# A hybrid decoder step: choice, gates and gathered gelus at later dense tiles, V group ahead of the gates

**Trace summary.** One profiled execution on the slowest core, in us unless ns is written; L12 is line 12 of the kernel. 1 busy time (PEld: TensorE's weight loads), 2 busy tenths in 40 slices (PEclk: granted clock), 3 DMA queues, 4 the chain that ended last, 5 costly groups with the idle time before them and its releaser, 6 DMA issues. The chain is left out here.

```text
span 4135.9 us, 45120 instructions
## 1 busy us (share of the span) xinstructions
PE 3845.6 (93%) x16358; PEld 2909.2 (70%) x16358; DVE 2677.1 (65%) x5461; ACT 634.9 (15%) x1113; POOL 1667.2 (40%) x1942
## 2 busy tenths in 40 slices
PE   7998699998999998999999987999889999989997
PEld 6887578754556666888878875886555566578886
DVE  4744653499999973454567447435999999734544
ACT  1201510111113320000012025001111133100000
POOL 2432223323334454666434321332333344546662
PEclk9998899999999999999999988999999999999998
DMA  6977368968888998999879762887788899989995
GB/s 227 341 277 269 99 225 293 315 249 282 309 298 314 381 391 323 371 374 370 299 251 336 273 231 69 289 301 258 288 281 312 294 337 369 399 332 368 377 364 215
DMA packets 406352, 1235.63 MB, mean 299 GB/s; under 512 B 43936, under 2 KB 125952, under 8 KB 405488
## 3 DMA queue, kind: packets, MB, share of 16 engines
q0 software_dynamic: 205472, 703.21, 47.0%
q1 hardware_dynamic: 146736, 482.78, 32.2%
q10 hardware_dynamic: 53952, 47.19, 3.5%
HBM read 995.63 MB, written 237.39 MB: 298 GB/s over the span
## 5 line engine op out<-in xcount | busy, mean ns | idle before, releaser
L930 PE MATMUL PS<-hT,AR 128*128 128x392 f32 x4096 | 1388.0, 499 | 32.5 <-ACT AR L1191 28.4
L930 PEld LDWEIGHTS PS<-hT,AR 128*128 128x128 f32 x4096 | 784.4, 193 | 598.1 <-ACT AR L1191 29.0
L971 PE MATMUL PS<-AR 128*128 128x264 f32 x4096 | 922.8, 388 | 33.3 <-DMA AR<-v_tab 33.3
L971 PEld LDWEIGHTS PS<-AR 128*128 128x128 f32 x4096 | 781.7, 191 | 174.4 <-issue 25.3
L694 PE MATMUL PS<-hT,ring 128*128 128x260 f32 x3840 | 860.9, 387 | 16.0 <-DVE hT L1258 10.2
L694 PEld LDWEIGHTS PS<-hT,ring 128*128 128x128 f32 x3840 | 736.1, 192 | 133.9 <-issue 11.8
L613 POOL DMA_INDIRECT AR<-v_tab,AR x312 | 343.8, 1102 | 576.9 <-DVE AR L1644 513.1
L1280 DVE STREAM_TRANSPOSE AR<-AR 128x1024 f32<-128x1024 f32 x228 | 278.8, 1237 | 432.6 <-DMA AR<-u_tab 299.7
L1675 DVE TENSOR_TENSOR AR<-AR 128x264 f32<-128x264 f32 x256 | 93.9, 428 | 505.9 <-DMA AR<-hidden 505.9
L1644 DVE SCALAR_TENSOR_TENSOR AR<-AR 128x1024 f32<-128x1024 f32 x308 | 395.2, 1283 | 23.9 <-DMA AR<-v_tab,AR 6.6
L613 POOL DMA_INDIRECT ring<-v_tab,AR x200 | 224.9, 1125 | 410.3 <-DVE AR L1644 383.5
(11 more groups left out here) (257 smaller groups left out, 3179.0 us busy)
## 6 DMA issues: line engine op xcount, KB each, us to landing
AR<-u_tab SPq DMA_DIRECT2D x64, 2048.0 KB, 12.6
AR<-v_tab SPq DMA_DIRECT2D x64, 2048.0 KB, 12.4
AR<-u_tab POOLq DMA_DIRECT2D x248, 512.0 KB, 6.5
u_rows<-AR POOLq DMA_DIRECT2D x448, 256.0 KB, 6.2
ring<-w SPq DMA_DIRECT2D x152, 512.0 KB, 6.6
hidden<-AR SPq DMA_DIRECT2D x64, 784.0 KB, 14.9
gates<-AR ACTq DMA_DIRECT2D x12, 2816.0 KB, 33.9
AR<-gates SPq DMA_DIRECT2D x64, 528.0 KB, 13.9
```

The source lines that it names most:

```text
L930: last = mm(PS[:, i % 4, 0:SIDE], U[j % 2][:, e, k, :], hT[:, k, T - SIDE:T], start=(k == 0), stop=(k == KT - 1))
L971: last = mm(PS[:, d, 0:DENSE], V[b][:, e, d * 128:(d + 1) * 128], W[b][:, e, :], start=(i == 0 and e == 0), stop=(i == NTG - 1 and e == TG ...
```

**Old kernel.**

| | before |
|---|---|
| median of 3 runs | 4136.25 us |
| the profiled execution: time, span | 4137.7 us, 4135.9 us |
| mean granted TensorE clock | 0.963 of full speed |
| TensorE busy | 3845.6 us, 93% |
| VectorE busy | 2677.1 us, 65% |
| GpSimd busy | 1667.2 us, 40% |
| ScalarE busy | 634.9 us, 15% |
| DMA, mean over the span | 299 GB/s |
| L930, products with u_tab | 1388.0 us, 4096 matmul passes (16 for a product) |
| L971, products with v_tab | 922.8 us, 4096 passes |

**Task.**

```python
def block(xb):
    q = (xb @ wq).reshape(tb, PEER_HEADS, 2, PEER_HALF)
    s = jnp.einsum('thcn,hckn->thck', q, keys).astype(jnp.float32)
    s_top, i_top = lax.top_k(s, PEER_TOPK)                       # 16 of 128, for each half
    cand = s_top[:, :, 0, :, None] + s_top[:, :, 1, None, :]
    cidx = i_top[:, :, 0, :, None] * PEER_KEYS + i_top[:, :, 1, None, :]
    sc, sel = lax.top_k(cand.reshape(tb, PEER_HEADS, PEER_TOPK * PEER_TOPK), PEER_TOPK)
    idx = jnp.take_along_axis(cidx.reshape(...), sel, axis=-1)
    gate = jax.nn.softmax(sc, axis=-1).reshape(tb, PEER_HEADS * PEER_TOPK)
    act = jax.nn.gelu(jnp.einsum('td,ted->te', xb, u_tab[idx]), approximate=False)
    return jnp.einsum('te,ted->td', gate * act, v_tab[idx])      # u_tab, v_tab: 16384 x 1024
```

**Patch.** The functions from slot to dense tile move by about eight tiles and get other slopes, the first exponentials and the quads come eight and ten tiles later, and the gathered gelus are met two tiles after `tile_of` instead of three. Six of the 40 tiles that were transposed ahead of the first choice are transposed inside it, one after every fourth step. `FIRST_IN` is group 30 instead of 29, so that the load of V group 0 stands ahead of the first gates in SyncE's order, and that of V group 1 behind them.

```diff
--- before.py
+++ after.py
@@ -57,6 +57,7 @@
 TURNS_BY_TILE = (2, 2, 2, 2, 9, 1, 1, 1)
 TURN_ONE = TURN_SAMPLE + TURN_CHUNK
 TURN_TWO = 2
+TURN_LAST = 6
 ONES = TURN_ONE - TURN_TWO
 ONE_AT, LATE_AT = TURN_IN, TURN_IN + TURN_ONE
 
@@ -71,10 +72,10 @@
 def tile_of(s):
 
     if s < 65:
-        return int(7 + 1.06 * s)
+        return int(15.5 + 1.096 * s)
     if s < 109:
-        return int(76 + 0.75 * (s - 65))
-    return int(109 + 0.484 * (s - 109))
+        return int(89 + 0.75 * (s - 65))
+    return int(122 + 0.25 * (s - 109))
 
 
 def tile_of_piece(p):
@@ -82,10 +83,10 @@
     return tile_of(2 * p / 9)
 
 
-EXP_AT = {6: 0} | {tile_of_piece((m - 1) * STEPS + 62) + 1: m for m in range(1, NBLK)}
+EXP_AT = {14: 0} | {tile_of_piece((m - 1) * STEPS + 62) + 1: m for m in range(1, NBLK)}
 TURN_AT = {tile_of_piece(m * STEPS) + 3: m for m in range(1, ND + 1)}
-GELU_AT = {g: tile_of(2 * g + 1) + 3 for g in range(SLOTS // 2)}
-QUADS_FROM = 80
+GELU_AT = {g: tile_of(2 * g + 1) + 2 for g in range(SLOTS // 2)}
+QUADS_FROM = 90
 
 
 def quads_after(i):
@@ -93,7 +94,7 @@
     return range(max(i - QUADS_FROM, 0) * 2, min(max(i + 1 - QUADS_FROM, 0) * 2, NQ))
 
 
-FIRST_IN = NTG - 3
+FIRST_IN = NTG - 2
 
 
 def sums_due(n):
@@ -1531,7 +1532,8 @@
                 own.restart()
                 norm(2 * l + 1, col[:, C_N2:C_N2 + 8])
 
-                for r in range(turned, turned + TURN_QUERY):
+                turned += TURN_QUERY - TURN_LAST
+                for r in range(turned - TURN_QUERY + TURN_LAST, turned):
                     turn_late(r)
                 own.restart()
                 dve.wait_ge(st_p, 32 * (l + 1))
@@ -1653,6 +1655,8 @@
 
                 for step in range(STEPS):
                     choose(0, step)
+                    if step % 4 == 3 and step < 4 * TURN_LAST:
+                        turn_late(turned + step // 4)
                 dve.wait_ge(x_cp, l + 1)
                 done = 0
                 for s in range(SLOTS + LAG):
```

**Effect.** Change in run time: -0.88%.

The changed kernel took 4096.47 us (median of 5 runs, 4093.85 to 4103.7) against 4136.25 us before. The ratio is 0.9912, with a 95% interval of 0.9894 to 0.9931: faster by 0.9%, or about 36 us.

What follows compares the result with a forecast made beforehand. The slowest of V, VectorE's gathered rows and the gates was to bound the results' start, with the gates last: store, loads, then gating. Starting near 1574 instead of 1589 us saves 15 us a layer, 30 in all: 4107 us, range 4086 to 4130.

Steps and rivals of the forecast that it cites:

- the main sum: Start of the results in each layer: at 1574 us instead of 1589, 15 us a layer, 30 us in all.
- three things that the results need: Before the dense results: V's first group, VectorE's gathered rows and the gates must be ready; the slowest decides the start.
- TensorE's stalls in the products, some 35 us a layer, vanish nearly all: Products with the first table: waits of at most 13 us meet 40 us or more of extra slack per meeting.
- The last product was put near 1535 us: End of the first layer's products: near 1535 us instead of 1577.5, a gain not reaching the end whole.
- The gates are the slowest of the three: Last gates' store before the results: issued about 1506 us, takes 50 to 62 us, lands at 1556 to 1568.
- The 9.6 us for loading gates and hidden rows: Between the gates' store and the gating: loads need 9.6 us more, read from 1563.4 to 1573.1 us before.
- VectorE ends its gathered rows at 1560 to 1568 us: End of VectorE's gathered rows, start of gating: 1560 to 1568 us instead of 1573.1, with first-table transfers done sooner.
- the 1574 us that I gave: First layer's results: likeliest start 1574 us within 1567 to 1580, after gates, their loads and one gating of about 1.5 us.
- Six turns inside the first choice help VectorE: VectorE's first choice: six turns folded into it count toward gathered rows ending at 1560 to 1568 us.
- V ahead of the gates will be there, and costs nothing: First V group, asked for at 1565.9 us before: now requested ahead of the gates and there in time; no cost counted.

**Why the prediction was right, and where its steps were not.**

The stretch, below, is the time from the first product with u_tab to the first result with v_tab in each layer. The time (4096.47 us for 4107, within the range of 4086 to 4130) and the number of the main sum (15 us off each layer's stretch; measured 15.0 and 16.9 us) held. The terms behind that number did not. The sum had the gates as the last of three things that the results need; VectorE's gathered rows are the last, the gates came far earlier than forecast, and the two errors cancelled. That the sum was met so closely is luck.

The main cause of the gain is the later tiles: alone, with the first V group still behind the gates, they took the stretch from 800.6 and 803.6 us to 777.2 and 779.1 us and the kernel to 4084.69 us, 47 us under the kernel before. V ahead of the gates alone, with the store of hidden group 30 that moves with it, took it to 4110.23 us, 21 us under. Together they give less than the tiles alone, by 5 to 8 us of each stretch. What moved with `tile_of` (the gelus, the turns of the choice, the exponentials, the quads) was not taken apart.

Why the later tiles help is not that TensorE's stalls are worth their length. The last product ends 54 us earlier (1523.0 instead of 1577.5 us), but the results cannot start before VectorE has gone through its gathered rows. The gain comes behind that. First, the last store of the gates is done earlier: it took 41.8 us instead of 62.7 us in the changed kernel, and 34.6 us with the tiles alone. In the kernel before SyncE asked for V only at 1565.9 us, behind that store, and TensorE started on it at 1589.2 us, 16 us after VectorE's first gating had begun; with the tiles alone V is asked for at 1542.2 us and nobody waits for it. Second, the end of VectorE's loop is shorter: from the first product to the first gating VectorE needed 775.6 us with the tiles alone, and 784.5 us before. It is won in the last 16 of VectorE's 128 slots, from dot 112 on (62.4 us with the tiles alone, 73.4 us before); up to dot 112 VectorE was 2 us slower. There the transfers run at over 400 GB/s, and in the kernel before two loads of u_tab (at 1511.8 and 1532.9 us) were issued in that time, in the new ones none; that this traffic is the reason is argued, not tested. In the changed kernel VectorE needed 784.0 us: the early V, with the hidden store that moves along, had taken this second part back. Moving V alone behind the gates again gave 4 to 5 us of it.

Point by point:

- *TensorE's stalls in the products, some 35 us a layer, vanish nearly all.* Right: the waits of 43.7 us for the turned choice and 28.4 us for gelus fell to nothing. The last product was put near 1535 us (35 us off 1577.5 is 1542.5, so the two figures do not fit each other) and ended at 1523.0 us. The 35 us left out two things: before, the products lost more than the two kinds of wait, 39 us in the first layer with those for the first quads, against half of 43.7 and 28.4, and TensorE ran at a granted clock of 0.93 instead of 0.99 in the first 213 us of the products. The windows that hold its stalls there read 0.70, 0.83 and 0.74, those between them 0.96 to 1.00.
- *The gates are the slowest of the three, the last store taking 50 to 62 us.* Wrong, and this is the step that failed: it took 41.8 us and was waited for until 1539.7 us, not 1556 to 1568. I carried the duration of the kernel before into a stretch with other traffic. With the old `tile_of`, where loads of u_tab follow it, the store took 62.7 us, and 67.2 us with V moved ahead. With the new one it took 41.8 to 43.8 us with V ahead and 34.6 to 36.1 us with V behind, so V's share is shown; that the missing loads of u_tab make the rest is argued from the traces. The 9.6 us for loading gates and hidden rows was misread too: it ends where VectorE, without idle time, went from its last gathered row to the gating, so it is VectorE's end and not the loads' duration.
- *VectorE ends its gathered rows at 1560 to 1568 us.* Wrong by a few us the other way: 1571.0 us. So the results did start near the 1574 us that I gave (1572.6), but released by VectorE's gating behind its last gathered row, 31 us after the gates' store was through; two errors met.
- *Six turns inside the first choice help VectorE.* Not borne out. With them put back ahead of the choice the kernel took 4095.45 us and the stretch 784.0 and 784.3 us, no more than with them (784.0 to 786.7 us over two traces). VectorE's lead ended in a wait of 16.1 us for exponentials that the same change had moved from product 6 to product 14, and in a further wait of 6.3 us for the first quad of TensorE at product 90.
- *V ahead of the gates will be there, and costs nothing.* The first half is right. The second was never priced, and it is the larger omission: asked for at 1501.9 us, at a time when the transfers run at 402 GB/s and VectorE waits for gathers, its 2 MB delay them. With V alone moved behind the gates the stretch was 779.6 and 779.8 us, against 784.0 to 786.7 us; in the whole time (4091.38 us against 4094.21 us) this lies within the spread. With the old `tile_of` V ahead cost VectorE as well: 79.2 us from dot 112 to the first gating instead of 73.4 us.

The size of the whole: two stretches give 31.9 us, and the medians differ by 39.8 us. In eight traces the rest of the span lies between 2517.9 and 2531.7 us, and the kernel before holds the highest value, though the code there is nearly the same in all of them. For the four kernels with one part changed the stretches and the whole times agree: V alone 16.3 and 21.4 us, tiles alone 47.9 and 47.0 us, turns back 35.9 and 36.2 us, two tiles earlier 62.0 and 61.3 us. So I take the 8 us left over for scatter of the rest; no run isolates it.

That the stretch's end is VectorE's chain, held by the order on the other engines, was tested by moving every meeting point two tiles (10.7 us) earlier. TensorE's wait for the gating fell from 50 to 35 us, nothing stalled in the products, and the kernel took 4070.33 us. The new tiles are therefore at least two tiles too late: they remove TensorE's stalls with more slack than is needed, and the slack is paid by VectorE. Where the best place lies between the old tiles and these was not measured.

On the transfers the Trainium skill, page "DMA: Bandwidth & Descriptors", section "Issuing engines are not separate DMA queues", says that DMAs started by different engines all run on the same 16 DMA engines and interleave. The traces agree: a load issued by SyncE delayed gathers issued by GpSimd, whose own volume had not changed (17.73 and 17.67 MB). Its section "Where 436 GB/s comes from" puts the ceiling of the 16 ports between a core's DMA engines and SBUF at 435.2 GB/s, and says that for transfers between HBM and SBUF a lower limit of about 358 GB/s binds. Here, with one core running, the 71 us before the first gating of the changed kernel ran at a mean of 402 GB/s, and 62 us with the tiles alone at 405 GB/s: under the first figure and above the second, and the measurement decides.

**What to carry to other kernels.**

When two engines meet in a fixed order, a meeting point that is moved later frees the one and may bind the other: look for the new wait on both (here 43.7 and 28.4 us of TensorE's became 100.3 us of TensorE's in another place, and 16.1 us of VectorE's). Before a load is asked for earlier, look at the share of the transfers in that stretch: where it is full, the earlier load is paid by whoever waits for data there, and "early enough" is better than "as early as possible". A DMA's duration under contention is not to be carried over to a schedule that takes the contention away.

**What the runs showed of the hardware that I had not expected.**

The same store of 2816 KB took from 34.6 us to 67.2 us in the eight traces, 62.7 us before and 41.8 us after. Before, the slices from its issue on ran near 410 GB/s, with loads of the products' table still among them. After, the last of those loads was issued at 1473.7 us, and around the store's issue the four slices from 1496.6 to 1506.1 us ran at only 55, 330, 295 and 367 GB/s, so the transfers had room at its start. With every meeting point two tiles earlier the store went out only 10.1 us behind the last of those loads instead of 24.2 us, and took 56.6 us.

The two parts of the change do not add: on the stretch V ahead is worth 8 us a layer alone and the tiles 24 us, and both together 15 to 20 us, since the early V spends what the tiles free.

TensorE's granted clock fell in the new wait and was regained slowly enough to be seen. The windows of the changed kernel (us; busy time of each engine; then clock, DMA share, GB/s):

```profile
1523.00:1540.00 17.00, 0.00 (x0) 0.00 (x0) 13.80 (x21) 1.00 (x4) 9.55 (x11) 0.57 1.04 412
1540.00:1572.00 32.00, 0.00 (x0) 0.00 (x0) 22.52 (x30) 0.61 (x3) 15.86 (x15) 0.50 1.03 408
1573.00:1578.00 5.00, 5.00 (x16) 3.95 (x16) 0.86 (x3) 0.00 (x0) 3.78 (x5) 0.65 1.03 414
1578.00:1590.00 12.00, 12.00 (x56) 10.24 (x55) 0.00 (x0) 0.00 (x0) 9.13 (x10) 1.00 0.35 131
```

TensorE sat out most of the 50 us at 0.50, the lower of its two levels (1.2 of 2.4 GHz); the first 5 us of results ran at 0.65 with 16 matmul passes, where 5 us at full clock hold 23 (56 in 12 us). That is under 2 us a layer. The kernel before paid about 2 us too, after its 11.8 us of idle time:

```profile
1590.00:1595.00 5.00, 5.00 (x13) 3.85 (x12) 0.00 (x0) 0.00 (x0) 0.00 (x0) 0.50 1.01 390
```

So a single long wait cost no more of the clock than a short one.
